# Query tiles of three attention sections taken in ascending instead of descending order

### Which function is being tuned?

```python
# each of the two layers of the second block
h = rmsnorm(x, norm_mix[l])
o_a = swa_mixer(...)      # window of 128 keys, sinks
o_b = nsa_mixer(...)      # compressed keys + selected blocks + window, gated
o_c = mla_mixer(...)      # causal, 8 heads, 64 + 32 features
merged = (g[:, :, 0] * (o_a @ w_br_a[l])
          + g[:, :, 1] * (o_b @ w_br_b[l])
          + g[:, :, 2] * (o_c @ w_br_c[l]))
x = x + merged @ w_out[l]
x = x + cross_attn(...)   # 256 memory keys, no mask
...
# inside a mixer, for every query row t
p = masked_probs(s, kpos <= t)
o = jnp.einsum('bhqk,bkhd->bqhd', p, v)
```

### What does the change do?

The three outer loops over the query tiles of sections 0, 1 and 2 run from 0 up to 3. The number of the output buffer (`og`) follows the new order. Section 3 is as before. No instruction is added, removed or resized.

```diff
-            for qt in reversed(range(TT)):
+            for qt in range(TT):
                 now = slice(P * qt, P * qt + P)
                 k0 = max(0, qt - 1)
                 for t in range(4):
                     pair(0, qt, P * (qt + 1 - k0), "window",
...
-            for qt in reversed(range(TT)):
+            for qt in range(TT):
                 now = slice(P * qt, P * qt + P)
                 out.append(dict(sec=1, qt=qt, nk=4 * CB, nb=1, kind="cmp", sink=None, gate=0, end=False,
...
-            for qt in reversed(range(TT)):
+            for qt in range(TT):
                 now = slice(P * qt, P * qt + P)
                 for t in range(4):
                     pair(2, qt, P * (qt + 1), "causal",
...
             for i, u in enumerate(out):
                 u["n"] = i
-                u["og"] = 4 * u["sec"] + (TT - 1 - u["qt"] if u["sec"] < 3 else u["qt"])
+                u["og"] = 4 * u["sec"] + u["qt"]
```

### Where does the old version spend its time?

One profiled execution on the slowest core, in us unless ns is written; L12 is line 12 of the kernel. 1 busy time (PEld: TensorE's weight loads), 2 busy tenths in 40 slices (PEclk: granted clock), 3 DMA queues, 4 the chain that ended last, 5 costly groups with the idle time before them and its releaser, 6 DMA issues.

```text
span 3395.2 us, 36971 instructions
## 1 busy us (share of the span) xinstructions
PE 3277.1 (97%) x14532; PEld 2105.3 (62%) x14532; DVE 1471.4 (43%) x2922; ACT 684.9 (20%) x1422; POOL 148.8 (4%) x106
## 2 busy tenths in 40 slices
PE   8999998999999999999999999999999999999998
PEld 3446345433433575765865888857467478568887
DVE  2352114212113646736644554346484375255533
ACT  2132111000002415413121000033361231210000
POOL 4400010000000100000000000000000000000000
PEclk9998998999999999999999999999999999999999
DMA  6110634999996121120221222221202112222221
GB/s 247 40 66 26 225 125 165 409 409 409 408 409 261 40 88 49 37 76 32 75 87 62 87 87 101 94 73 58 75 8 87 57 57 97 71 75 87 87 93 68
DMA packets 118635, 433.42 MB, mean 128 GB/s; under 512 B 13120, under 2 KB 13888, under 8 KB 117696
## 3 DMA queue, kind: packets, MB, share of 16 engines
q1 hardware_dynamic: 114768, 417.91, 33.0%
q10 hardware_dynamic: 3696, 13.16, 1.0%
HBM read 427.87 MB, written 3.15 MB: 127 GB/s over the span
## 4 chain that ended last, share of the span: by engine, by line
PE 85%; DVE 6%; DMA 4%; ACT 2%; issue 1%; DVEq 1%; POOL 0%; ACTq 0%; SPq 0%
PE bank L605 83%; DMA ring<-in_stream 2%; PE bank L1171 2%; DMA arena<-in_stream 2%; DVE arena L2088 1%; DVE arena L2113 1%; DVE arena L2110 1%; DVEq L2087 0%; ACT arena L1469 0%; DVE bank L2079 0%; ACT arena L1432 0%; DVE arena L2138 0%; DVE arena L2105 0%; DVE bank L2075 0%; ACT arena L1502 0%
## 5 line engine op out<-in xcount | busy, mean ns | idle before, releaser
L605 PE MATMUL bank<-arena 128*128 128x256 f32 (+14 forms) x5448 | 954.8, 389 | 36.3 <-ACT arena L1469 9.1
L605 PEld LDWEIGHTS bank<-arena 128*128 128x128 f32 (+4 forms) x5448 | 610.1, 173 | 324.8 <-issue 184.1
L605 PE MATMUL bank<-h,ring 128*128 128x256 f32 (+1 forms) x2000 | 672.8, 491 | 3.0 <-ACT rstd L1512 1.7
L605 PEld LDWEIGHTS bank<-h,ring 128*128 128x128 f32 x2000 | 384.2, 193 | 263.0 <-issue 230.8
L605 PE MATMUL bank<-arena,ring 128*128 128x256 f32 (+2 forms) x1888 | 513.5, 426 | 5.0 <-DVE y L1793 3.5
L605 PEld LDWEIGHTS bank<-arena,ring 128*128 128x128 f32 (+1 forms) x1888 | 336.8, 186 | 165.7 <-issue 122.4
L605 PE MATMUL bank<-ring,arena 128*64 128x512 f32 (+2 forms) x1184 | 282.7, 603 | 22.3 <-ACT arena L1315 11.5
L605 PE MATMUL bank<-y,ring 128*128 128x256 f32 (+1 forms) x800 | 253.9, 473 | 1.5 <-DVE y L1874 1.5
L605 PE MATMUL bank<-y,arena 128*128 128x256 f32 (+1 forms) x1032 | 231.8, 381 | 0.0
L1652 POOL TENSOR_TENSOR sq<-sq 128x512 f32<-128x512 f32 (+1 forms) x62 | 78.9, 1273 | 3179.8 <-ACT sq L1296 3179.8
L605 PEld LDWEIGHTS bank<-ring,arena 128*64 128x64 f32 (+2 forms) x1184 | 90.6, 139 | 203.9 <-issue 157.3
(11 more groups left out here) (299 smaller groups left out, 2445.1 us busy)
## 6 DMA issues: line engine op xcount, KB each, us to landing
ring<-in_stream SPq DMA_DIRECT2D x629, 512.0 KB, 4.6
arena<-in_stream SPq DMA_DIRECT2D x168, 512.0 KB, 12.8
x<-in_xT ACTq DMA_DIRECT2D x1, 2048.0 KB, 11.0
arena<-in_memT ACTq DMA_DIRECT2D x2, 1024.0 KB, 6.3
outT<-h ACTq DMA_DIRECT2D x8, 256.0 KB, 2.1
arena<-in_ctxT ACTq DMA_DIRECT2D x1, 1024.0 KB, 5.8
y<-in_inv ACTq DMA_DIRECT2D x1, 1024.0 KB, 4.8
memory_kv<-arena ACTq DMA_DIRECT2D x1, 1024.0 KB, 3.9
```

The source lines that it names most:

```text
L605: ins = pe.matmul(out, lhsT, rhs, start=start, stop=stop, skip_group_check=loose)
```

### How long did it take before?

| | |
|---|---|
| median of three runs | 3396.05 us (3391.85 to 3396.96) |
| profiled execution: its own time, its span | 3396.96 us, 3395.2 us |
| TensorE matmul busy (PE) | 3277.1 us, 97% |
| VectorE busy (DVE) | 1471.4 us, 43% |
| ScalarE busy (ACT) | 684.9 us, 20% |
| mean granted TensorE clock | 0.981 of full speed |
| chain that ended last, by engine | PE 85%, DVE 6%, DMA 4%, ACT 2% |
| PE's waits for VectorE's scaling at L2110 and L2113 | 13.9 us in 36 waits, 10.3 us in 25 |

### What was expected?

TensorE was taken to set the end nearly everywhere (97% busy). The terms summed as -4 - 2 - 4 + 3 = -7 us, of which 6 were taken off: 3390 us, with a range of 3383 to 3399.

### Faster or slower?

The edit cost 0.77% of the run time.

The kernel after takes 3417.6 us in the median (3412.1 to 3419.9), the kernel before 3394.0 us (3390.0 to 3397.0); the ratio is 1.0077 with a 95% interval of 1.0061 to 1.0092. Ascending order costs about 24 us where 6 us less were forecast. The profiled execution of the kernel after took 3416.8 us and has a span of 3415.0 us, 19.8 us more than the span of before.

The account below looks back on a forecast made before the run.

Parts of the forecast that it names:

- the effect of the clock behind the start gaps: At section starts, the clock, 0.50 behind the first exponential's wait, now slows units with little work; put at zero.
- The dense tail and the merges: Six merges now follow dense work instead of an idle tail with the clock at 0.57; 4 us taken back.
- VectorE's four differences: In section 2, differences of 1.22 us each move to where VectorE has slack; 2 us per layer off, 4 in all.
- the drain of the large units: At section ends, TensorE covers less of a 512-key unit's softmax; about 0.5 us in each of six, 3 us added.
- The compressed-key units: The last tile's compressed-key unit moves from a section's start to between large units; perhaps 1 us per layer off.
- the rival explanation: Across the sections, ascending order costs by new waits for VectorE and ScalarE, the clock a side effect; no chance given.
- The other side: Small units behind start gaps hold the clock low, drain exposed: 1.5 us more per section, about 3402 us; slower 0.1.

### Why was the prediction wrong?

**The main cause of the outcome is TensorE's clock at the start of the third section (latent attention).** The forecast had put the effect of the clock behind the start gaps at zero, as "an uncertain gain or loss"; this term is the step that failed, and it cost about 19 us. In ascending order that section ran at a mean granted clock of 0.80 and took 59.3 us in both layers; in descending order it took 54.8 us at 0.91 and 50.3 us at 0.99. With this one section ascending and the others descending, the kernel already took 3411 us, 19 us more than before. With ascending order kept everywhere, and throw-away matmuls that closed this section's idle gaps of 0.79, 1.08 and 0.41 us, its clock stayed at 1.00, it took 51.4 us although it held more work, and the kernel came back from 3418 to 3399 us. So by either test about 19 of the 24 us hang on the clock of one section in two layers. The interval of the first test is 12 to 26 us, and in the two profiled executions this section is 13.6 us longer (4.5 and 9.1).

The clock is granted at two levels, 1.2 and 2.4 GHz. In the kernel after it fell at 1568 us, behind three gaps of which none was longer than 1.08 us, and it stayed low until about 1592 us while TensorE was busy without a break. The Trainium skill, page "TensorE: Matmul & The Clock Gate", section "What's actually happening", says that "the default state is throttled, and activity releases the throttle"; the trace agrees in that the level stayed high when throw-away matmuls filled the gaps, but here a TensorE that the profile calls 100% busy was left at the low one for 24 us.

**Where the argument went astray.** The forecast had the low clock slow units with little work, and gave that no price. They lose much: at half the clock TensorE is busy all the time in them and is the limit. A 128-key unit of the third section (its transpositions and products, beside the scores of a 256-key unit) came every 3.55 us at the low clock (transpositions at 1571.56 and 1575.11 us), and every 2.63 us at the high one (1570.72 and 1573.35 us in the kernel with the gaps closed, its throw-away matmuls included). And the stretch grew: at the start of this section the clock had been low for 10 us in one layer and not at all in the other, and it was low for about 24 us in both layers afterwards. The kernel with this section alone in ascending order has the same lengths (59.2 and 59.3 us) and the same granted clock (0.80) there.

**The dense tail and the merges: right, with the size underrated.** The prediction took 4 us back from merges that follow dense units, whose clock was low in the kernel before. Its mean over a merge's first 4 us was 0.57 to 0.77 in five of the six merges and 1.00 in the sixth. In the kernel after it was 1.00 in all six (the first eight products took 1.99 us instead of 3.63 us for one of them), and the stretches behind the sections became shorter by 5.9 us in all.

**VectorE's four differences and the drain of the large units: right in sign and nearly in size.** In the third section the forecast took 2 us per layer off for the differences and put 0.5 us on for the drain, 1.5 us less together. TensorE's waits for VectorE's scaling, behind the start of the section, went from 0.31 + 0.21 + 1.57 + 0.20 = 2.3 us to 0.77 + 0.18 = 0.95 us, 1.3 us less (0.9 with the new wait of 0.41 us at the start). In the second section (layer 1) the last such wait grew from 0.74 to 0.90 us, less than the 0.5 us that were priced.

**The compressed-key units: wrong.** They were to bring 1 us per layer once they lay between large units. Instead, the second section became 3.5 and 2.9 us longer. In layer 0 most of that is the clock (granted 0.92 instead of 0.96): TensorE's busy time rose by 2.7 us and its idle time by 0.8 us. Layer 1 shows the waits at the same granted clock of 0.94 before and after: TensorE's idle time in the section rose from 6.5 us (89.08 - 82.62) to 9.9 us (92.01 - 82.12). Its waits, of the kernel after and then of the kernel before (waited for: us in total, times, longest):

```profile
PE bank L1171 <- DVE arena L2113: 5.1, 11, 0.9
...
PE bank L1171 <- DVE arena L2102: 2.6, 4, 0.9
PE bank L605 <- ACT arena L1463: 1.5, 1, 1.5
```

```profile
PE bank L1171 <- DVE arena L2113: 4.5, 12, 0.7
...
PE bank L1171 <- DVE arena L2102: 1.5, 2, 1.1
```

A new wait for the first compressed unit's exponential (L1463, 1.5 us) stands at the start, where the scores behind it are of 128 keys instead of 512, and the four compressed units' scaling (L2102) is waited for four times instead of twice. This is the true part of the rival explanation, that ascending order costs by waits: about 3 us in layer 1. The kernel with the closed gaps in the third section still exceeded the kernel before by 6 us. How much of that is waits is not shown: in its profiled execution the second section of layer 0 ran at a mean granted clock of 0.84 and took 96.9 us, against 89.2 us before, and no run tried the second section alone.

**The other side was named, and priced too low.** The strongest opposite case named in the forecast was that small units behind the gap hold the clock low for several units; it was given 3402 us with a chance of 0.1 for slower. The mechanism was the one that happened. It was priced at 1.5 us per section; in the third section it cost 4.5 and 9.1 us in the profiled executions.

**What stays open.** What makes the clock fall and what sets the length of the low stretch is not settled. In the third section with the largest units first it was low for 10 and 0 us in the two layers of the kernel before, and for about 3 and 17 us in the kernel that differs from ascending order by moving only the last query tile of this section to its front; with four small units first and the largest behind them for about 20 and 7 us, the 20 us running on through 512-key scores. With 128- and 256-key units first it was 24 us in both layers of three kernels, one of which had some throw-away matmuls. Shown is that with all three start gaps filled the clock did not fall in this section in either layer; whether by the missing gaps or by the added work, no run separates.

### What carries over to other kernels?

When work is reordered on TensorE, look at what follows each idle gap and at the granted clock there, not only at the waits: price the low clock as TensorE's busy time up to doubled over the stretch, and ask whether the units in it are still limited by the other engines at half speed. A section's end can be repaid by dense work (5.9 us here) while its start costs more. Where the clock falls behind gaps of a microsecond, filling every one of them with throw-away matmuls can cost less than it gives (19 us gained here); filling some of them gained 14 us in the median, with executions spread over 26 us.

### What did the runs show of the hardware?

- Gaps of 0.79, 1.08 and 0.41 us within some 6 us were followed by 24 us at 1.2 GHz with TensorE busy throughout; with these gaps filled by throw-away matmuls the clock stayed at 2.4 GHz in both layers.
- The same gap need not have the same effect: in the kernel before, a gap of 1.25 us ahead of 512-key scores was followed by 10 us at 1.2 GHz in one layer, and one of 1.24 us at the same place by none in the other.
- The same program's execution time followed the clock: with throw-away matmuls in all three sections and ascending order, executions took from 3390.5 us at a mean granted clock of 0.986 to 3416.0 us at 0.980.
- TensorE can be busy without a break and stay at the low clock: for 24 us in the third section of the kernel after, and for 10 of 10 us in a window of the second section of the kernel with the gaps filled in the third, within a low stretch of about 31 us.
- A section's length in one trace is a poor measure of the median where the clock is in play: the kernel with one section ascending had a profiled span 9 us and a median 19 us above that of before.
